# Zero-padded score matmuls, gate logits as rows, and four reorders in a chain of four transformer layers

## What was changed

The parts of the change:

- MLA: the rotated queries of the two heads of a pair stand in two 128-row tiles, the other head's 64 rows being zero, so each second score matmul has 128 rows. The swapped halves that the rotation needs are copied by ScalarE from PSUM (four copies for each pair) instead of by VectorE; the division by the query norm comes after the rotation, and for the first pair its reciprocal too.
- Forgetting attention: selecting matrix and gate sums have 128 rows, the added ones zero. The gate logits are computed with the 8 heads as output rows and 512 tokens as columns, copied by ScalarE, and turned back by four transposes behind the keys; the later gate steps move one place down the list.
- Reorders: the first pass of sums of the MLA start stands between the two keys; in MLA's second pair two value tiles stand ahead of the second turn and the other two ahead of the head's values; in the second pair of the other two attentions half of the second query block stands ahead of the first turn; in their last pair VectorE normalizes the last head ahead of the held additions.

In the diff below, lines of context are cut.

```diff
@@ -380,7 +380,7 @@
     m.q, m.k, m.v = view(0, 1024, 2), view(1024, 1024, 2), view(2048, 1024, TT)
-    m.q_pe, m.k_pe = view(3072, 512), view(3584, 512)
+    m.q_pe, m.k_pe = (view(3072, 512), view(5376, 512)), view(3584, 512)
     m.probs, m.probs2, m.turned = view(4096, 1280), view(5376, 1280), view(6656, 1280)
...
@@ -875,7 +875,9 @@
     if t == "mla":
-        pe.wait_ge(*m.upto("mla_pe_in", p + 1))
+        pe.wait_ge(*m.upto("mla_pe_in", 2 * p + 2))
+        if head == 0:
+            pe.wait_ge(*m.upto("pe_clear", 2))
     if t == "fox" and head == 0:
@@ -900,10 +902,9 @@
         if t == "mla":
-            half = slice(ROPE * j, ROPE * j + ROPE)
-            last = mm(out, m.q_pe[half, tile], m.k_pe[half, 0:w], start=False, stop=True)
+            last = mm(out, m.q_pe[j][:, tile], m.k_pe[:, 0:w], start=False, stop=True)
         else:
-            last = mm(out, m.sel_r[0:64, head, :], m.c_rows[0:64, 0:w], start=False, stop=True)
+            last = mm(out, m.sel_r[:, head, :], m.c_rows[:, 0:w], start=False, stop=True)
         last.then_inc(s(f"{t}_scores"), 1)
@@ -960,7 +961,11 @@
             if p > 1:
-                output_added(p - 2, 5), output_added(p - 2, 6)
+                output_added(p - 2, 5)
+                if t == "mla":
+                    output_added(p - 2, 6)
+        elif p > 1 and t != "mla":
+            output_added(p - 2, 6)
         elif p and t == "mla":
@@ -996,6 +1001,7 @@
                 wait("pe_scaled", p + 1)
+                wait("pe_swapped", 4 * p + 4)
             w = tuple(a.rearrange("p k (j n) -> p k j n", j=2)[:, :, :, NOPE:NOPE + MV] for a in parts("k", p))
@@ -1039,21 +1045,24 @@
+    def second_queries(p, chunks):
+
+        if 0 in chunks:
+            if p > 1:
+                output_added(p - 2, 6)
+        w, out = weight(m, unit("q", p), 2048, KC), b[query_bank(t, p, 1)][:, :]
+        for k in chunks:
+            hi, lo = w[0][:, k, P:2 * P], w[1][:, k, P:2 * P]
+            mm(out, hi, m.h_hi[:, k, :], start=k == 0, stop=False)
+            mm(out, hi, m.h_lo[:, k, :], start=False, stop=False)
+            last = mm(out, lo, m.h_hi[:, k, :], start=False, stop=k == KC - 1)
+        if KC - 1 in chunks:
+            last.then_inc(s("blocks_done"), 1)
+
     def last_pair():
...
         a, c = 2 * p, 2 * p + 1
-        q1 = b[query_bank(t, p, 1)][:, :]
-
-        def second_queries(chunks):
-            w = weight(m, unit("q", p), 2048, KC)
-            for k in chunks:
-                hi, lo = w[0][:, k, P:2 * P], w[1][:, k, P:2 * P]
-                mm(q1, hi, m.h_hi[:, k, :], start=k == 0, stop=False)
-                mm(q1, hi, m.h_lo[:, k, :], start=False, stop=False)
-                last = mm(q1, lo, m.h_hi[:, k, :], start=False, stop=k == KC - 1)
-            if KC - 1 in chunks:
-                last.then_inc(s("blocks_done"), 1)
@@ -1088,9 +1097,9 @@
         turn_out(a - 2)
-        second_queries(range(0, 4))
+        second_queries(p, range(0, 4))
         pe_turn(m, pe, t, a - 1)
-        second_queries(range(4, KC))
+        second_queries(p, range(4, KC))
         head_values(a - 1)
@@ -1138,25 +1147,27 @@
             pe.wait_ge(*m.upto("lat_std", 2))
-            keys(0, 0), keys(0, 1)
+            keys(0, 0)
             pe_sums(m, pe, b[0], (4,), False, True).then_inc(s("lat_sums"), 1)
+            keys(0, 1)
             pe.wait_ge(*m.upto("lat_lo", 5))
...
         else:
-            gates = pe_fox_gates(m, pe) if t == "fox" else [lambda: None] * 3
+            gates = pe_fox_gates(m, pe) if t == "fox" else [lambda: None] * 4
             before_q()
...
                 keys(0, 0), keys(0, 1)
-            values(0, 0)
             gates[1]()
-            values(0, 1)
+            values(0, 0), values(0, 1)
             gates[2]()
-            values(0, 2), values(0, 3)
+            values(0, 2)
+            gates[3]()
+            values(0, 3)
         pe_scores(m, pe, t, 0)
@@ -1170,6 +1181,7 @@
                 rotated_queries(p)
+                values(p, 0), values(p, 1)
             else:
@@ -1177,13 +1189,22 @@
             pe_turn(m, pe, t, c)
-            values(p, 0), values(p, 1)
-            head_values(c)
-            values(p, 2), values(p, 3)
+            if p == 1:
+                values(p, 2), values(p, 3)
+                head_values(c)
+            else:
+                values(p, 0), values(p, 1)
+                head_values(c)
+                values(p, 2), values(p, 3)
         else:
             queries(p, 0)
-            pe_turn(m, pe, t, a)
-            queries(p, 1)
+            if p == 1:
+                second_queries(p, range(0, 4))
+                pe_turn(m, pe, t, a)
+                second_queries(p, range(4, KC))
+            else:
+                pe_turn(m, pe, t, a)
+                queries(p, 1)
             head_values(a)
@@ -1236,8 +1257,16 @@
         pe.wait_ge(*m.upto("fox_wf_lo", 1))
+        for k in range(KC):
+            mm(b[4][0:8, :], m.wf_hi[:, k, :], m.h_hi[:, k, :], start=k == 0, stop=False)
+            mm(b[4][0:8, :], m.wf_hi[:, k, :], m.h_lo[:, k, :], start=False, stop=False)
+            last = mm(b[4][0:8, :], m.wf_lo[:, k, :], m.h_hi[:, k, :], start=False, stop=k == KC - 1)
+        last.then_inc(s("fox_rows"), 1)
+
+    def turn_logits():
+        pe.wait_ge(*m.upto("fox_rows_in", 1))
         for t in range(TT):
-            last = pe_tokens(m, b[4][:, 8 * t:8 * t + 8], (m.wf_hi, m.wf_lo), (m.h_hi, m.h_lo), KC, t, 8)
+            last = nc.tensor.transpose(b[4][:, 8 * t:8 * t + 8], m.tmp[0:8, 0, t * P:(t + 1) * P], m.ident[0:8, 0:8])
         last.then_inc(s("fox_logits"), 1)
@@ -1255,7 +1284,7 @@
-    return [logits, running_sums, turn_sums]
+    return [logits, turn_logits, running_sums, turn_sums]
@@ -1684,8 +1713,19 @@
+    def swap(p):
+
+        act.wait_ge(*m.upto("blocks_done", BLOCK[f"mla.p{p}", "pe"]))
+        if p:
+            act.wait_ge(*m.upto("mla_pe_steps", 2 * p))
+        for n in range(4):
+            src = b[rotated_bank(p)][32 * (n ^ 1):32 * (n ^ 1) + 32, :]
+            run(m.tmp[32 * n:32 * n + 32, 0, :], src, ACT.Copy).then_inc(s("mla_pe_swapped"), 1)
+
     def project_first():
         if t == "mla":
+            act.wait_ge(*m.upto("k_pe_in", 1))
+            swap(0)
             split("mla.p1")
@@ -1708,6 +1748,7 @@
             exps(c)
+            swap(p)
             turned(c)
@@ -1774,6 +1815,8 @@
     s, b, run = m.sem, m.bank, m.nc.scalar.activation
+    act.wait_ge(*m.upto("fox_rows", 1))
+    run(m.tmp[0:8, 0, :], b[4][0:8, :], ACT.Copy).then_inc(s("fox_rows_in"), 1)
     split_v()
@@ -1792,7 +1835,7 @@
     act.wait_ge(*m.upto("sel_in", 16))
-    run(m.sel_r[0:64, :, :], m.sel[0:64, :, :], ACT.Copy).then_inc(s("fox_sel"), 1)
+    run(m.sel_r[:, :, :], m.sel[:, :, :], ACT.Copy).then_inc(s("fox_sel"), 1)
...
@@ -1992,6 +2035,8 @@
         v.memset(m.eps[:, n:n + 1], value).then_inc(s("set_up"), 1)
+    for j in range(2):
+        v.memset(m.q_pe[j][ROPE * (1 - j):ROPE * (1 - j) + ROPE, :], 0.0).then_inc(s("pe_clear"), 1)
     for k in range(KC):
@@ -2195,11 +2240,28 @@
-            dve.wait_ge(*m.upto("mla_pe_in", p))
-        v.scalar_tensor_tensor(out=m.tmp[:, 2, :], in0=b[rotated_bank(p)][:, :], scalar=MLA_SCALE, in1=m.rb_q, op0=ALU.mult, op1=ALU.mult)\
+            dve.wait_ge(*m.upto("mla_pe_in", 2 * p))
+        swapped, turned, both = (m.tmp[:, n, :] for n in range(3))
+        dve.wait_ge(*m.upto("mla_pe_swapped", 4 * p + 4))
+        v.scalar_tensor_tensor(out=turned, in0=b[rotated_bank(p)][:, :], scalar=MLA_SCALE, in1=m.rope_cos[:, :], op0=ALU.mult, op1=ALU.mult)\
             .then_inc(s("mla_pe_scaled"), 1)
+        v.scalar_tensor_tensor(out=swapped, in0=swapped, scalar=MLA_SCALE, in1=m.rope_sin[:, :], op0=ALU.mult, op1=ALU.mult)\
+            .then_inc(s("mla_pe_steps"), 1)
         dve.wait_ge(*m.upto("mla_pe_scaled", p + 1))
-        dve_rotate(m, dve, m.q_pe, m.tmp[:, 2, :], m.tmp[:, 0, :], m.tmp[:, 1, :], "mla_pe_steps", lambda n: 6 * p + n).then_inc(s("mla_pe_in"), 1)
+        dve.wait_ge(*m.upto("mla_pe_steps", 2 * p + 1))
+        v.tensor_tensor(both, turned, swapped, ALU.add).then_inc(s("mla_pe_steps"), 1)
+        if p == 0:
+            rows_of_queries()
+        dve.wait_ge(*m.upto("mla_pe_steps", 2 * p + 2))
+        for j in range(2):
+            half = slice(ROPE * j, ROPE * j + ROPE)
+            v.tensor_tensor(m.q_pe[j][half, :], m.tmp[half, 2, :], m.rb_q[half, :], ALU.mult).then_inc(s("mla_pe_in"), 1)
+
+    def rows_of_queries():
+
+        dve.wait_ge(*m.upto("lat_std", 3))
+        v.reciprocal(m.rb_q, m.rb_q).then_inc(s("lat_rows"), 1)
+        dve.wait_ge(*m.upto("lat_rows", 2))
@@ -2230,9 +2292,6 @@
             take("k", 0, 0), take("k", 0, 1)
-            dve.wait_ge(*m.upto("lat_std", 3))
-            v.reciprocal(m.rb_q, m.rb_q).then_inc(s("lat_rows"), 1)
-            dve.wait_ge(*m.upto("lat_rows", 2))
             take_rotated(0), take("q", 0, 0), take("q", 0, 1)
@@ -2298,7 +2357,7 @@
```

(10 more changed lines are left out.)

## The computation

```python
def _mla(x, positions, ...):
    q = (cq @ w_uq).reshape(b, s, h, MLA_NOPE + MLA_ROPE)          # 8 heads, 128 + 64
    q = concatenate([q[..., :MLA_NOPE], _rope(q[..., MLA_NOPE:], positions, MLA_ROPE_THETA)], -1)
    k_pe = _rope(ckv[..., None, MLA_KV_LORA:], positions, MLA_ROPE_THETA)   # one for all heads
    k = concatenate([kv[..., :MLA_NOPE], broadcast_to(k_pe, ...)], -1)
    # causal softmax((q k^T) * scale) v, then @ w_o
...
def forgetting_attention(h, w_in, b_f, w_out):
    proj = h @ w_in                                    # q, k, v and 8 gate logits per token
    log_f = log_sigmoid(proj[..., 3 * D_MODEL:] + b_f)
    c = cumsum(log_f, axis=1)
    # s = (q k^T) * scale + (c_i - c_j), causal softmax, times v, then @ w_out
```

## Where the time went without the edit

| what | value |
|---|---|
| median of 3 runs | 2628.12 us (2627.57 to 2630.05) |
| the profiled execution's own time | 2628.26 us |
| its span in the trace | 2626.4 us |
| TensorE (PE) busy | 2568.7 us, 98% of the span |
| its weight loads (PEld) | 2101.7 us, 80% |
| GpSimd (POOL) | 1055.1 us, 40% |
| VectorE (DVE) | 1027.0 us, 39% |
| ScalarE (ACT) | 854.4 us, 33% |
| granted TensorE clock, mean | 0.99 of full |

### One profiled run, no edit

One profiled execution on the slowest core, in us unless ns is written; L12 is line 12 of the kernel. 1 busy time (PEld: TensorE's weight loads), 2 busy tenths in 40 slices (PEclk: granted clock), 3 DMA queues, 4 the chain that ended last, 5 costly groups with the idle time before them and its releaser, 6 DMA issues.

```text
span 2626.4 us, 32269 instructions
## 1 busy us (share of the span) xinstructions
PE 2568.7 (98%) x12191; PEld 2101.7 (80%) x12191; DVE 1027.0 (39%) x1844; ACT 854.4 (33%) x1221; POOL 1055.1 (40%) x824
## 2 busy tenths in 40 slices
PE   8998999999998999999999999999999999999998
PEld 6566888888887888888877788888877877888887
DVE  5456444456676444436223422223222132322224
ACT  4334322234555322223333422222322322322222
POOL 4122444444332444443332344444434333444443
PEclk9899999999999999998999999999999999999999
DMA  5112232223211332232222222222322222222222
GB/s 167 51 49 69 96 96 96 96 96 97 71 59 49 129 96 96 96 96 77 64 65 65 80 97 96 96 96 96 121 74 86 81 80 80 89 96 96 96 96 80
DMA packets 161325, 230.52 MB, mean 88 GB/s; under 512 B 10886, under 2 KB 127628, under 8 KB 161100
## 3 DMA queue, kind: packets, MB, share of 16 engines
q1 hardware_dynamic: 161228, 229.17, 26.8%
HBM read 227.06 MB, written 2.10 MB: 87 GB/s over the span
## 4 chain that ended last, share of the span: by engine, by line
issue 40%; PE 35%; POOL 23%; DVE 1%; ACT 0%; POOLq 0%; DMA 0%; SPq 0%; DVEq 0%
POOL w_lo L642 23%; PE bank L668 5%; PE bank L669 4%; PE bank L670 4%; PE bank L681 2%; PE bank L680 2%; PE bank L679 2%; PE bank L1379 2%; PE bank L1380 2%; PE bank L1381 2%; PE bank L1405 1%; PE bank L904 1%; PE bank L901 1%; PE bank L1392 1%; PE bank L865 0%
## 5 line engine op out<-in xcount | busy, mean ns | idle before, releaser
L642 POOL TENSOR_TENSOR w_lo<-w_raw,w_hi 128x512 fp32r<-128x512 f32 (+1 forms) x820 | 1054.9, 1318 | 1548.5 <-ACT w_hi L1529 1548.5
L1529 ACT ACTIVATE w_hi<-w_raw 128x2048 fp32r<-128x2048 f32 (+1 forms) x205 | 392.2, 1913 | 653.9 <-PE bank L681 390.4
L668 PE MATMUL bank<-h_hi,w_hi 128*128 128x512 f32 x1488 | 583.9, 392 | 2.1 <-DVE x_residual L2035 1.2
L669 PE MATMUL bank<-h_lo,w_hi 128*128 128x512 f32 x1488 | 579.8, 390 | 0.0
L670 PE MATMUL bank<-h_hi,w_lo 128*128 128x512 f32 x1488 | 579.7, 390 | 0.0
L2037 DVE TENSOR_TENSOR x_residual<-x_residual,bank 128x512 f32<-128x512 f32 x496 | 336.6, 686 | 353.2 <-PE bank L681 306.7
L679 PE MATMUL bank<-w_hi,act_hi 128*128 128x512 f32 x952 | 371.3, 390 | 0.0
L681 PE MATMUL bank<-w_hi,act_lo 128*128 128x512 f32 x952 | 370.4, 389 | 0.0
L680 PE MATMUL bank<-w_lo,act_hi 128*128 128x512 f32 x952 | 370.4, 389 | 0.0
L668 PEld LDWEIGHTS bank<-h_hi,w_hi 128*128 128x128 f32 x1488 | 279.7, 188 | 66.5 <-issue 8.1
L670 PEld LDWEIGHTS bank<-h_hi,w_lo 128*128 128x128 f32 x1488 | 279.7, 188 | 58.4
(11 more groups left out here) (244 smaller groups left out, 3092.7 us busy)
## 6 DMA issues: line engine op xcount, KB each, us to landing
w_raw<-in_ffn_w_in SPq DMA_DIRECT2D x44, 1024.0 KB, 5.1
w_raw<-in_ffn_w_up SPq DMA_DIRECT2D x32, 1024.0 KB, 5.4
w_raw<-in_ffn_w_down SPq DMA_DIRECT2D x32, 1024.0 KB, 4.9
w_raw<-in_ret_w_in SPq DMA_DIRECT2D x24, 1024.0 KB, 5.2
w_raw<-in_ffn_w_out SPq DMA_DIRECT2D x22, 1024.0 KB, 4.9
w_raw<-in_diff_w_qkv SPq DMA_DIRECT2D x12, 1024.0 KB, 5.1
w_raw<-in_fox_w_in SPq DMA_DIRECT2D x12, 1024.0 KB, 5.3
w_raw<-in_ret_w_out SPq DMA_DIRECT2D x8, 1024.0 KB, 5.0
```

What stands on the lines that cost most here:

```text
L642: nc.gpsimd.tensor_tensor(m.w_lo[:, sl, at], m.w_raw[:, sl, at], m.w_hi[:, sl, at].bitcast(F32), ALU.subtract)\
L668: mm(out, hi, x[0][:, k, :], start=k == 0, stop=False)
L669: mm(out, hi, x[1][:, k, :], start=False, stop=False)
L1529: m.nc.scalar.activation(m.w_hi[:, sl, 0:width], m.w_raw[:, sl, 0:width], ACT.Copy).then_inc(m.sem("w_hi_ready"), 1)
```

## Forecast, written ahead of the run

The prediction took the kernel to be bound by TensorE, busy 98% of the span. Its terms, -24 - 11.5 + 2 - 6 + 2 = -37.5 us, gave 2590 us, range 2580 to 2606.

## Timing with the edit

New time over old: 0.9826, so faster.

The changed kernel takes 2582.52 us (median of 4 runs, 2581.51 to 2583.47) against 2627.85 us: 45.3 us less, ratio 0.9826 (95% interval 0.9809 to 0.9843).

The account below looks back on a forecast made before the run.

Parts of the forecast that it names:

- The rival that the prediction named: Score matmuls: the 1.5 us belong to alternating accumulation, not row count; with copy stalls and clock drops, 2634 us; slower 0.02.
- 16 heads at 1.5 us, -24 us: MLA and forgetting attention scores: zero padding removes row-count changes of about 0.2 us each, 1.5 us per head, about -24 us.
- The first MLA head was to stay at half clock: First MLA head's matmuls: still at half clock after the change, since the wait barely shrinks; no separate term in the sum.
- Logits, -11.5 us: Forgetting attention's gate logits: 16.0 us becomes 5.5 us plus 0.5 us of transposes, and 1.5 us behind come back; about -11.5 us.
- +2 us for what hangs on them: Behind the logits: the gate chain starts later against its consumers and the values' weights are split later, +2 us.
- Reorders, -6 us: The turns' 13.9 us of waits for normalized probabilities: two or three get more work ahead of them, -6 us.
- ScalarE's copies, +2 us: MLA pairs: ScalarE's four copies in each pair delay its copy of the turned probabilities, +2 us.

## Looking back

### Why the prediction was right in time, and where its steps missed

The forecast was 2590 us (range 2580 to 2606); measured were 2582.5 us. **The main cause is the change of row count in TensorE's stream**: with the 64-row score matmuls put back alone the kernel took 2612.9 us, so padding is worth 30.4 of the 45.3 us, some 24 us of it in the heads and most of the rest in the clock (point 2). With those 64-row matmuls kept, but grouped behind the 128-row ones of a head, it took 2589.5 us; so it is the change that costs, about 0.2 us each time, and not the short matmul. The rival that the prediction named, that the time belongs to two matmuls adding in turn into one tile, falls too: the padded kernel keeps that order, and an MLA head takes 4.3 us. The weight loads show where it goes: at a change of row count they start only with their own matmul, while between matmuls of equal row count they start ahead, under the running one (0.2 to 0.3 us between 128-row matmuls, and 0.2 us between two 64-row ones of the grouped run). The Trainium skill, page "TensorEngine Tiling (Array Packing)", section "Key Properties" under "Tiling Modes", says "Mode switching requires drain: Changing tiling mode (not just tile) drains the TensorE". By that rule, the trace agrees in that each change of rows costs time, about 0.2 us in this kernel; that this time is a drain, no row shows by itself.

1. **16 heads at 1.5 us, -24 us: right.** MLA heads went from 5.77 to 4.3 us, and a head of the forgetting attention gave the same 1.5 us, which had been an assumption.
2. **The first MLA head was to stay at half clock, since its wait barely shrinks: missed, twice.** The wait did not shrink but grew, from 2.84 to 4.72 us. The query norm's reciprocal (3.35 us) now stands behind the rotation on VectorE, which first waits for ScalarE's copies; and the two products behind it took 2.88 us instead of 1.4, while GpSimd was making weights. The first score came 3.1 us later, of which 1.9 us are the longer wait and up to 1.3 us lie within what this point varies between runs. Yet the stretch at half clock behind the wait fell from 13.7 to 3.4 us, and it was 3.3 to 6.0 us in the five other traces without alternating rows. With the 64-row matmuls put back, the same 4.7 us wait was again followed by 13.7 us at half clock. Of the 5.0 to 6.2 us that the first head lost that way, 3.5 to 4.7 came from the clock (less the 1.5 of any head). So in these traces the alternating rows go with a clock that stays low as well as costing time themselves; why the clock returns sooner without them, no run here shows.
3. **Logits, -11.5 us and +2 us for what hangs on them: right.** The front of the forgetting attention gained 9.7 us, with 1.4 us lost on the values' weights. With the 8-column matmuls put back alone the kernel took 2593.9 us, 11.3 us more; its front took 11.4 us more, which leaves 1.7 us as the cost of what hangs on the logits. The clock was at 1.00 when these matmuls began, and it fell to 0.50 among them, with TensorE and its weight loads shown as busy all the time.
4. **Reorders, -6 us: mis-sized.** In the two attentions with held additions they gave about 13.9 us (11.8 in the differential attention, 2.1 at the end of the forgetting one). The forecast took -6 us from 13.9 us of waits at the turns, by more work ahead of two or three of them. In fact the three waits that these moves touch (5.0, 2.3 and 2.0 us) went whole, and the slow clock behind the first two went with them. The step that was priced too low is VectorE's order: in the differential attention it had stood 4.5 us for a block that TensorE issued later, with the normalization queued behind a held addition of 0.69 us, and the rest of the normalization then took some 3.5 us longer beside GpSimd. With that order put back alone the kernel took 2590.4 us, 7.9 us more; with half a query block put back behind the first turn it took 2586.5 us, of which 2.6 us arose in the differential attention and 0.5 us at the forgetting attention's turn. Alone, these two give back 6.0 and 2.6 of the 11.8 us. The other 3.2 us are not shown by a run. Some 2.5 us of them may be clock (an estimate: at half clock the kernel before ran 3.4 us behind the 2.3 us wait and 5.0 us behind the 5.0 us one, these two runs 0 and 3.4 us, and half of the difference is lost). In MLA the sign was wrong: the value tiles moved ahead of the second turn wait 2.5 us for keys that VectorE takes out behind the normalization. Moved back, that stretch was 2.25 us shorter, but only 0.65 us of it shows at the same clock, and the time of 2581.7 us could not be told from 2582.5.
5. **ScalarE's copies, +2 us: about right in the pairs** (two waits of 0.7 us), but the forecast left out their share in the first pair's start, above.

The misses were of opposite sign, and it is luck that they left the time inside the range: +2 to +3 us at the start and +2.3 us in MLA's second pair (1.6 us of it a slow clock that two other runs of this order lack) against some -4.7 us of clock in the first head and -7.9 us of reorders in the other two attentions. Without the first two the time would have come out near 2578 us, below the range (an estimate from these sums).

### What to carry to other kernels

Where TensorE is the limit, look at the weight-load rows: a load that starts with its own matmul, and "issue" as the reason, can mark a seam. Here a change of the number of rows was one, at about 0.2 us. Pad the short operand with zeros where its columns are streamed anyway, or group the short matmuls. In an engine's fixed order, price an instruction by the wait in front of it and not by its own time: everything queued behind it waits too (here 4.5 us ahead of a 0.69 us addition), and a longer wait of TensorE can be paid again in clock. Before a slow stretch is credited to an edit, look whether it comes and goes in runs whose edits lie elsewhere: one such stretch was worth 1.6 us here.

### What the runs showed of the hardware that was not expected

- The clock's return after the same wait of 4.7 us depended on what TensorE ran behind it: 3.4 to 6.0 us at half clock with 128-row scores (five traces), 3.3 us with grouped 64-row ones, 13.7 us with alternating ones. Behind the wait TensorE was recorded as fully busy in each case.
- A wait of the same length need not have the same clock behind it. Behind 2.5 us at the moved value tiles the changed kernel's trace has 3.4 us at half clock; the traces with the held addition and with the 8-column logits put back have the same wait and stay at full clock.
- VectorE slows beside GpSimd. The product of two 64x512 operands in SBUF took 0.69 us as a rule (median 687 ns) and up to 1.71 us; an operation on one element for each partition (the ratio of the differential attention) took 0.22 us, but 1.03 us twice in the run with the held addition put back. The slow cases lie where GpSimd makes low parts of weights:

```profile
L2258 DVE TENSOR_TENSOR work<-work x8: 682/687/1707, 68.6 to 182.3; 64x512 f32<-64x512 f32 x8
```

```profile
65.23 5.69 POOL L642 TENSOR_TENSOR w_lo<-w_raw,w_hi 128x544 fp32r<-128x544 f32 x4 [17.97 <-ACT w_hi L1558]
```

The first row gives, for the changed kernel's eight products, their count and then minimum, median and maximum in ns; the second is GpSimd beside the two slow ones at 68.6 us. The Trainium skill, page "SBUF — State Buffer", section "Who interferes with whom", says that a VectorE instruction with two SBUF inputs contends with a GpSimd instruction that reads SBUF. By that rule, the trace agrees for these products.
